# Retention with q, k, v and scores as pairs of fp16 halves, and its tiles in another order among the gate tiles

## The diff under test

q and k are summed into a float32 buffer by GpSimd, copied as fp16 by ScalarE, and the low halves come from a GpSimd subtraction. v is written as fp16 by ScalarE from PSUM, and VectorE writes the low half. Masked scores go through a ring of three float32 buffers: VectorE writes, ScalarE copies the high half, GpSimd subtracts for the low half. The 16 meta tokens' operands are stacked in one tile of 80 partitions (v: high at 0, low at 32, high at 64; scores: high at 0, high at 32, low at 64), so that one matmul adds their three products. The sums of squares stay float32. The order of tiles on TensorE becomes the list RETENTION.

```diff
+RETENTION = (("S", 0), ("S", 1), ("GR", 0), ("O", 0), ("S", 2), ("GR", 1), ("O", 1), ("N", 0), ("S", 3), ("O", 2), ("N", 1),
+             ("O", 3), ("N", 2), ("GR", 2), ("N", 3), ("GR", 3), ("GR", 4), ("GR", 5), ("GR", 6), ("GR", 7))
...
 # GpSimd
             for i in range(8):
                 pool.wait_ge(S["rot_mul"], i + 1)
-                nc.gpsimd.tensor_tensor(qk[:, i, :], rot[0][:, :], rot[1][:, :], ALU.add).then_inc(S["rot_ready"], 1)
+                if i >= 2:
+                    pool.wait_ge(S["qk_lo"], i - 1)
+                nc.gpsimd.tensor_tensor(qs[i % 2][:, :], rot[0][:, :], rot[1][:, :], ALU.add).then_inc(S["rot_sum"], 1)
+                if i:
+                    qk_low(i - 1)      # waits for qk_hi, then qkp low = qs - qkp high
...
+            for hh in range(HEADS):
+                for k in range(1, NT):
+                    n = hh * NT + k
+                    pool.wait_ge(S["sc_hi"], n + 1)
+                    nc.gpsimd.tensor_tensor(scp[hh % 2][:, k - 1, 1, :], s32[n % 3][:, :], scp[hh % 2][:, k - 1, 0, :], ALU.subtract).then_inc(S["sc_lo"], 1)
 # ScalarE
             for hh in range(HEADS):
                 act.wait_ge(S["mask_arg"], hh + 1)
                 nc.scalar.activation(mask[:, hh, :], marg[0][:, :], ACT.Exp).then_inc(S["mask_ready"], 1)
-                if hh < 3:
-                    raw_hi(C_Q + 3 + hh)
+                for i in (2 * hh, 2 * hh + 1):
+                    act.wait_ge(S["rot_sum"], i + 1)
+                    nc.scalar.activation(qkp[:, i, 0, :], qs[i % 2][:, :], ACT.Copy).then_inc(S["qk_hi"], 1)
+                    if hh < 3 and i % 2 == 0:
+                        raw_hi(C_Q + 3 + hh)
...
+            score_high(0)
+            score_high(1)
+            gate_silu(0)
+            out_rows(0)
+            score_high(2)
+            gate_silu(1)
+            out_rows(1)
+            norm_root(0)
+            score_high(3)
...
 # VectorE
-            raw_lo(C_V + 2)
-            raw_lo(C_V + 3)
-            raw_lo(C_V + 4)
-            raw_lo(C_V + 5)
+            for c in range(4):
+                raw_lo(C_V + 2 + c)
+                for k, (_, p) in enumerate(TS):
...
+                    nc.vector.scalar_tensor_tensor(lo, pair(j, 0, CW, p), 1.0 / W_S, hi, ALU.mult, ALU.subtract).then_inc(S["v_split"], 1)
...
+            def scores(hh):
+                for k, (s0, p) in enumerate(TS):
+                    n, j = hh * NT + k, AT[("S", hh, k)]
+                    dve.wait_ge(S["tile_done"], j + 1)
+                    if n >= 3:
+                        h3, k3 = divmod(n - 3, NT)
+                        dve.wait_ge(S["sc_hi"], n - 2)
+                        if k3:
+                            dve.wait_ge(S["sc_lo"], (NT - 1) * h3 + k3)
...
+                    nc.vector.scalar_tensor_tensor(s32[n % 3][0:p, :], full(j, 0, p), DK ** -0.5,
+                                                   mask[0:p, hh, U0 - s0:U0 - s0 + T], ALU.mult, ALU.mult).then_inc(S["sc_ready"], 1)
...
             for hh in range(HEADS):
+                scores(hh)
+            raw_lo(C_GR + 2)
+            og(0)
+            yain_product(0)
...
 # TensorE
+            for step, a in RETENTION:
+                if step == "S":
                     for k, (s0, p) in enumerate(TS):
-                        n = begin(("S", hh, k))
-                        end(wide(n, p, [(qk[:, 4 + hh, s0:s0 + p], qk[:, hh, :])]))
+                        n = begin(("S", a, k))
+                        end(wide(n, p, three([qkp[:, 4 + a, q, s0:s0 + p] for q in range(2)], [qkp[:, a, q, :] for q in range(2)])))
...
+                        terms = [(vx[0:80, c:c + 128], scx[a % 2][0:80, :])]
+                        for k in range(NT - 1):
+                            terms += three([vp[:, k, q, c:c + 128] for q in range(2)], [scp[a % 2][:, k, q, :] for q in range(2)])
+                        end(wide(n, 128, terms))
```

More of the change, by code:

```diff
@@ L140, in job_list @@
         for k in range(NT):
-            add(("V", c, k), "v_evac", c * NT + k + 1)
-    for h in range(HEADS + 1):
-        if h < HEADS:
+            add(("V", c, k), "v_split", c * NT + k + 1)
+    for step, a in RETENTION:
+        if step == "S":
             for k in range(NT):
-                add(("S", h, k), "sc_ready", h * NT + k + 1)
-        if h >= 1:
+                add(("S", a, k), "sc_ready", a * NT + k + 1)
+        elif step == "O":
             for j in range(2):
[L148 to L151, removed]
+                add(("O", a, j), "sq_ready", 2 * (2 * a + j) + 2)
+        elif step == "N":
+            add(("N", a), "rms_root", a + 1)
+        else:
+            add(("GR", a), "silu_ready", a + 1)
     for c in range(4):
@@ L207 @@
         "z_skip z_mul p_sub p_sum p_hi p_dup p_lo p_low y_done yb_prod yb_hi yb_split "
-        "dec_exp dec_ln dec_neg mask_arg mask_ready rot_mul rot_a rot_ready v_evac sc_ready sq_ready rms_root rms_inv "
+        "dec_exp dec_ln dec_neg mask_arg mask_ready rot_mul rot_a rot_sum qk_hi qk_lo pads_two v_hi v_dup v_split sc_ready sc_hi sc_dup sc_lo sc_lox sq_ready rms_root rms_inv "
         "silu_ready og_ready yain_prod yain_hi yain_split gate_ready mix_a mix_b mix_sum mix_hi mix_split h2_ready "
@@ L339, in build @@
         mask = sb("mask", [128, HEADS, UW], F32, TOP + 24896)
+        qs = [sb(f"qs{i}", [128, T], F32, TOP + 16960 + 2112 * i) for i in range(2)]
+        s32 = [sb(f"s32_{i}", [128, T], F32, at) for i, at in enumerate((TOP + 8512, TOP + 10624, TOP + 21184))]
+        tbr = [sb(f"tbr{i}", [128, T], F32, TOP + 16960 + 2112 * i) for i in range(2)]
+        sgr = [sb(f"sgr{i}", [128, T], F32, YA + 16896 + 2112 * i) for i in range(2)]
         qk = sb("qk", [128, 8, T], F32, TOP + 39744)
-        v = sb("v", [128, NT, D], F32, TOP + 56640)
-        sc = [sb(f"sc{i}", [128, NT, T], F32, TOP + 77120 + 10560 * i) for i in range(2)]
+        qkp = sb("qkp", [128, 8, 2, T], F16, TOP + 39744)
+        vp = sb("vp", [128, NT - 1, 2, D], F16, TOP + 56640)
+        vx = sb("vx", [128, D], F16, TOP + 73024)
+        scp = [sb(f"scp{i}", [128, NT - 1, 2, T], F16, TOP + 77120 + 9504 * i) for i in range(2)]
+        scx = [sb(f"scx{i}", [128, T], F16, TOP + 85568 + 9504 * i) for i in range(2)]
         marg = [sb(f"marg{i}", [128, UW], F32, TOP + 77120 + 3712 * i) for i in range(2)]
@@ L508, in _, with qk_low @@
                     nc.gpsimd.tensor_tensor(psp[:, f, 1, :], tz[0][:, :], psp[:, f, 0, :], ALU.subtract).then_inc(S["p_lo"], 1)
+            pool.wait_ge(S["y_done"], 8)
+            for t in scx:
+                nc.gpsimd.memset(t[:, :], 0.0).then_inc(S["pads_two"], 1)
+            def qk_low(i):
+                pool.wait_ge(S["qk_hi"], i + 1)
+                nc.gpsimd.tensor_tensor(qkp[:, i, 1, :], qs[i % 2][:, :], qkp[:, i, 0, :], ALU.subtract).then_inc(S["qk_lo"], 1)
             for i in range(8):
                 pool.wait_ge(S["rot_mul"], i + 1)
-                nc.gpsimd.tensor_tensor(qk[:, i, :], rot[0][:, :], rot[1][:, :], ALU.add).then_inc(S["rot_ready"], 1)
+                if i >= 2:
[3 more added lines that the diff above has]
+                    qk_low(i - 1)
+            pool.wait_ge(S["mask_arg"], HEADS)
+            nc.gpsimd.memset(vx[:, :], 0.0).then_inc(S["pads_two"], 1)
+            qk_low(7)
+            for hh in range(HEADS):
[3 more added lines that the diff above has]
+                    nc.gpsimd.tensor_tensor(scp[hh % 2][:, k - 1, 1, :], s32[n % 3][:, :], scp[hh % 2][:, k - 1, 0, :], ALU.subtract).then_inc(S["sc_lo"], 1)
             pool.wait_ge(S["tile_done"], AT[("YA", KD - 1)] + 1)
@@ L710, in _, with score_high, out_rows @@
                     if c == 0 and k == 0:
[L711 to L714, removed]
+                        act.wait_ge(S["pads_two"], 3)
+                    cols = slice(CW * c, CW * c + CW)
+                    to = vp[:, k - 1, 0, cols] if k else vx[0:p, cols]
+                    nc.scalar.activation(to, pair(j, 0, CW, p), ACT.Copy, scale=1.0 / W_S).then_inc(S["v_hi"], 1)
+                    if k == 0:
+                        nc.scalar.activation(vx[64:64 + p, cols], pair(j, 0, CW, p), ACT.Copy, scale=1.0 / W_S).then_inc(S["v_dup"], 1)
+            def score_high(hh):
+                if hh >= 2:
+                    act.wait_ge(S["tile_done"], AT[("O", hh - 2, 1)] + 1)
+                for k, (_, p) in enumerate(TS):
+                    n = hh * NT + k
+                    act.wait_ge(S["sc_ready"], n + 1)
+                    to = scp[hh % 2][:, k - 1, 0, :] if k else scx[hh % 2][0:p, :]
+                    nc.scalar.activation(to, s32[n % 3][0:p, :], ACT.Copy).then_inc(S["sc_hi"], 1)
+                    if k == 0:
+                        nc.scalar.activation(scx[hh % 2][32:32 + p, :], s32[n % 3][0:p, :], ACT.Copy).then_inc(S["sc_dup"], 1)
+            def out_rows(hh):
                 for j2 in range(2):
@@ L717, in _, with norm_root @@
                     act.wait_ge(S["tile_done"], j + 1)
```

(125 more changed lines are left out.)

## The program it belongs to

```python
xn = rms_norm(h, norm1_g[l])               # h: 16 meta tokens + 512 tokens, 1024 features
proj = xn @ w_in[l]
q, k, v, g_ret, u_hy, gate_a, gate_b = jnp.split(proj, offs, axis=-1)
q = rotary(q.reshape(B, T, 4, 128), pos)
k = rotary(k.reshape(B, T, 4, 128), pos) * 128 ** -0.5
v = v.reshape(B, T, 4, 256)
o = bidir_retention(q, k, v, log_sigmoid(decay_fwd), log_sigmoid(decay_bwd))
#   = ((q k^T) * mask) v for each head, with mask = exp(-decay * distance)
o = head_rms_norm(o, ret_head_norm_g[l]).reshape(B, T, 1024)
y_a = (jax.nn.silu(g_ret) * o) @ w_ret_out[l]
...                                        # Hyena branch y_b, gates, w_o, 16 experts, final norm
```

## Where the time went without the edit

| | |
|---|---|
| median of three runs | 1776.96 us |
| profiled execution | 1777.41 us, span 1775.6 us |
| TensorE matmul busy | 1535.4 us (86%) |
| VectorE busy | 1309.7 us (74%) |
| ScalarE busy | 1019.0 us (57%) |
| GpSimd busy | 285.8 us (16%) |
| granted TensorE clock, mean | 0.943 |

### Its profile

One profiled execution on the slowest core, in us unless ns is written; L12 is line 12 of the kernel. 1 busy time (PEld: TensorE's weight loads), 2 busy tenths in 40 slices (PEclk: granted clock), 3 DMA queues, 4 the chain that ended last, 5 costly groups with the idle time before them and its releaser, 6 DMA issues.

```text
span 1775.6 us, 44903 instructions
## 1 busy us (share of the span) xinstructions
PE 1535.4 (86%) x20486; PEld 1194.8 (67%) x20486; DVE 1309.7 (74%) x790; ACT 1019.0 (57%) x649; POOL 285.8 (16%) x140
## 2 busy tenths in 40 slices
PE   5989989999999999966888988798779878978875
PEld 3756756877688888766676767576757665766552
DVE  6856756833443234376999999999999999999983
ACT  4432432331233232366887777777787787787773
POOL 2233233100000100332074001100110111011100
PEclk9999999999999999978999989899899989989987
DMA  9300402230019341347999999999999999999993
GB/s 319 119 1 16 157 25 72 72 95 24 1 69 335 108 133 48 130 164 287 417 427 415 429 424 422 423 429 422 424 422 430 423 422 423 429 422 423 422 409 108
DMA packets 81428, 476.69 MB, mean 268 GB/s; under 512 B 5222, under 2 KB 50792, under 8 KB 56009
## 3 DMA queue, kind: packets, MB, share of 16 engines
q1 hardware_dynamic: 78829, 470.31, 65.2%
q0 software_dynamic: 1968, 4.92, 1.4%
q10 hardware_dynamic: 556, 0.32, 0.1%
HBM read 464.78 MB, written 10.75 MB: 268 GB/s over the span
## 4 chain that ended last, share of the span: by engine, by line
PE 35%; DMA 31%; DVE 17%; ACT 9%; issue 7%; POOL 1%; SPq 0%; ACTq 0%; DVEq 0%; POOLq 0%
PE ps_all L1336 24%; DMA slot<-in_w_exp_down 15%; DMA slot<-in_w_exp_gate 12%; DVE wl L1271 10%; ACT wh L826 6%; PE ps_all L1359 3%; DMA slot<-in_w_exp_up 2%; PE ps_all L1465 2%; PE ps_all L1503 1%; DVE wsp L905 1%; PE ps_all L1417 1%; DMA h_rows<-ye,tok 1%; ACT wsp L575 1%; PE ps_all L1680 1%; DVE tmz L1046 1%
## 5 line engine op out<-in xcount | busy, mean ns | idle before, releaser
L1271 DVE SCALAR_TENSOR_TENSOR wl<-slot,wh 128x4096 f16<-128x4096 f32 x184 | 815.2, 4459 | 51.9 <-ACT wh L826 51.6
L826 ACT ACTIVATE wh<-slot 128x4096 f16<-128x4096 f32 x184 | 664.1, 3616 | 181.7 <-DMA slot<-in_w_exp_down 66.6
L1680 PE MATMUL ps_all<-xcur,wl 128*128 128x66 f16 x4096 | 414.1, 197 | 140.6 <-ACT hid L834 107.8
L1680 PEld LDWEIGHTS ps_all<-xcur,wl 128*128 128x128 f16 x4096 | 394.5, 102 | 142.9 <-ACT hid L834 106.8
L1681 PE MATMUL ps_all<-xcur,wh 128*128 128x66 f16 x4096 | 413.6, 198 | 2.7 <-issue 2.6
L1682 PE MATMUL ps_all<-xcur,wh 128*128 128x66 f16 x4096 | 413.3, 200 | 1.5 <-issue 1.5
L1681 PEld LDWEIGHTS ps_all<-xcur,wh 128*128 128x128 f16 x4096 | 394.7, 100 | 4.7 <-issue 4.5
L1682 PEld LDWEIGHTS ps_all<-xcur,wh 128*128 128x128 f16 x4096 | 394.7, 100 | 2.9 <-issue 2.9
L1336 PE MATMUL ps_all<-xnt,wsp 128*128 128x272 f16 (+1 forms) x2688 | 309.5, 277 | 2.1 <-POOL xnt L478 1.8
L1336 PEld LDWEIGHTS ps_all<-xnt,wsp 128*128 128x128 f16 x2688 | 262.7, 98 | 47.9 <-issue 3.8
L548 POOL DMA_INDIRECT h_rows<-ye,tok x16 | 104.7, 6544 | 796.8 <-ACT ye L843 796.8
(11 more groups left out here) (267 smaller groups left out, 1650.7 us busy)
## 6 DMA issues: line engine op xcount, KB each, us to landing
slot<-in_w_exp_gate SPq DMA_DIRECT2D x64, 2048.0 KB, 21.0
slot<-in_w_exp_up SPq DMA_DIRECT2D x64, 2048.0 KB, 21.2
slot<-in_w_exp_down SPq DMA_DIRECT2D x64, 2048.0 KB, 21.3
raw<-in_w_in SPq DMA_DIRECT2D x32, 1024.0 KB, 6.0
raw<-in_w_ret_out SPq DMA_DIRECT2D x4, 1024.0 KB, 11.8
raw<-in_w_hy_out SPq DMA_DIRECT2D x4, 1024.0 KB, 8.2
raw<-in_w_o SPq DMA_DIRECT2D x4, 1024.0 KB, 5.0
win_t<-in_c_win SPq DMA_DIRECT2D x2, 1280.0 KB, 7.7
```

The costliest lines, as they stand in the source:

```text
L826: nc.scalar.activation(wh[c % RING][:, :], slot[(c + 2) % SLOTS][:, :], ACT.Copy, scale=W_S).then_inc(S["w_hi"], 1)
L1271: nc.vector.scalar_tensor_tensor(wl[c % RING][:, :], slot[(c + 2) % SLOTS][:, :], W_S, wh[c % RING][:, :], ALU.mult, ALU.subtract).then_in ...
L1680: nc.tensor.matmul(dst, lo, xcur[:, k, 0, :], start=k == 0 and t % TIL == 0, stop=False, skip_group_check=True)
```

## Timing with the edit

Faster: a run takes 0.93% less time than it did.

The changed kernel takes 1760.45 us (median of four runs, 1759.43 to 1764.33) against 1777.63 us before: a ratio of 0.9907, with a 95% interval from 0.9890 to 0.9924, so 17.2 us less.

A forecast was written before the change was run, and what follows sets the result against it. The prediction took TensorE to set the pace of retention and the projections behind it. A gain of 25.5 us less 3.5 us of waits and 5.7 us in rotation gave 16.3 us, so 1760.5 us, between 1750 and 1772.

The forecast's parts named there:

- Main cause: Retention on TensorE: 70.7 us of float32 passes and waits go, 45.1 us of mostly fp16 matmuls come, a gain of 25.5 us.
- New waits in retention: TensorE in retention: loses 1.5 us ahead of the first gate tile and 2 us at the fourth head's scores, 3.5 us.
- The rotation stage: Rotation, paced by VectorE: three mask steps lose about 1.3 us each, three weight splits start behind a 0.61 us copy; 5.7 us.
- That nothing behind retention takes the gain back: Stages behind retention: they start earlier as they stand and take back none of the gain.
- The slower outcome: Retention and gate tiles: waits lower TensorE's clock, half of 88 us at half speed adds 44 us, about 1805 us; slower 0.08.

## Looking back

### Why the prediction was right, and where it was not

**Main cause: right.** The prediction said that TensorE's own passes make up retention and that three fp16 products cost less than one float32 product. They do: a float32 product is two passes, 0.484 us together in the kernel before, and in the changed kernel the 24 fp16 matmuls of an output tile take 2.70 us, so three products take 0.34 us; in the output tiles the meta tokens, stacked, take one matmul for all three. Retention without its gate tiles fell from 70.7 to 47.6 us. With q, k, v and scores in fp16 halves and the order of tiles left as it was, it was 52.2 us (the kernel 1763.89 us, against 1777.64 before and 1760.45 with both parts of the change); with the new order alone, in float32, it was 65.8 us (the kernel 1773.86 us). So within retention the halves bring 18 us and the order 5 us, which is what the four waits of 1.25 us for the squares had cost. With a fourth product, low times low, added to the changed kernel, TensorE had 104 matmuls more, worth 11.7 us, and the kernel took 10.1 us more: the other engines do not set the pace.

**New waits in retention: right in kind, too large.** 1.5 us ahead of the first gate tile and 2 us at the fourth head's scores were foreseen; they were 0.7 us (0.28 and 0.40) and 1.3 us (0.15 and 1.16). The second is mostly, as forecast, a PSUM bank that waits for a square root. The matmuls themselves take the other 45.6 us, where 45.1 was forecast.

**The rotation stage: wrong.** The prediction took 5.7 us for it: three of VectorE's mask steps (two operations each) lengthened by a second operation per tile on GpSimd, and weight splits, in which VectorE writes the low fp16 half of a weight, that start behind an added copy on ScalarE. From VectorE's first rotation operation to the matmul that its last one releases it was 39.45 us and is 39.11 us: nothing. The timeline of the changed kernel shows why (POOL is GpSimd, DVE is VectorE):

```profile
336.94 0.70 DVE L1204 TENSOR_SCALAR marg<-utab,dec 128x928 f32<-128x928 f32 x1
336.99 1.81 POOL L531 TENSOR_TENSOR qs<-rot,rot 128x528 f32<-128x528 f32 x1 [1.13 <-DVE rot L1216]
337.68 2.10 DVE L1205 SCALAR_TENSOR_TENSOR marg<-utab,dec,marg 128x928 f32<-128x928 f32 x1
338.77 2.07 POOL L525 TENSOR_TENSOR qkp<-qs,qkp 128x528 f16<-128x528 f32 x1
...
341.96 1.31 POOL L531 TENSOR_TENSOR qs<-rot,rot 128x528 f32<-128x528 f32 x1 [1.12 <-DVE rot L1216]
...
343.17 2.29 DVE L985 SCALAR_TENSOR_TENSOR wsp<-raw,wsp 128x2048 f16<-128x2048 f32 x1 [1.28 <-ACT wsp L605]
343.23 3.28 POOL L525 TENSOR_TENSOR qkp<-qs,qkp 128x528 f16<-128x528 f32 x1
...
364.49 1.19 POOL L525 TENSOR_TENSOR qkp<-qs,qkp 128x528 f16<-128x528 f32 x1
```

GpSimd's added subtraction, 1.19 us alone, stretches to 2.07 and 3.28 us beside VectorE's steps and ends 1.06 and 1.05 us behind them: it came second, and so it waited, not VectorE. The Trainium skill, "SBUF — State Buffer", section "SBUF: two separate sides", says that where a VectorE instruction has two inputs in SBUF and GpSimd's reads SBUF, whichever starts first gets the port pair that they share for the whole instruction; the trace agrees for these two. VectorE does lose to GpSimd's sum, which both kernels have: the second operation of a mask step takes 2.10 us behind it, 1.18 us otherwise. In the kernel before, two of the four mask steps went that way, and in the other two the first operation took 1.85 us instead of 0.70; in the changed kernel all four went that way. So a mask step costs 2.8 to 3.0 us in both. The added copy delays each weight split by 0.53 us (its wait grew from 0.75 to 1.28 us), but the split then starts when GpSimd's sum is all but over and ahead of its subtraction, and takes 2.29 us. In the kernel before it met the sum halfway:

```profile
341.40 1.32 POOL L511 TENSOR_TENSOR qk<-rot,rot 128x528 f32<-128x528 f32 x1 [3.15 <-DVE rot L1136]
342.07 2.80 DVE L905 SCALAR_TENSOR_TENSOR wsp<-raw,wsp 128x2048 f16<-128x2048 f32 x1 [0.75 <-ACT wsp L575]
```

**The start of the v tiles: missed.** The prediction had no term for it. The first low half of v now stands on VectorE behind a weight split, and that one behind ScalarE's copies of q and k. The fifth v tile needs the bank that this low half frees: 2.7 us of wait, and 1.7 us in matmuls at the lower clock behind it. With the first low halves of v put ahead of the split, the way to the first score tile was 3.8 us shorter and the wait 0.57 us; the kernel took 1757.71 us, 2.7 us less by the medians, with intervals that overlap.

**That nothing behind retention takes the gain back: nearly.** The projections behind retention took 165.1 us in both kernels, but the first 96 matmuls of the output projection w_o took 12.64 us instead of 10.97, at a granted clock of 0.87 instead of 1.00.

**The slower outcome** that was named, a TensorE clock that falls through retention, did not come: the granted clock is 1.00 from 415 to 516 us.

The total of 1760.5 us met the measured 1760.45 us partly by luck: a cost of 5.7 us in the rotation stage that did not exist stands in for one of 4.2 us ahead of the first score tile, nearly all at the v tiles, and 1.7 us at w_o. Retention itself gained 23.1 us where 22.0 was forecast, and the gain of the whole is 17.2 us and not 16.3, from a kernel before that took 1777.63 us beside the changed one and 1776.96 us when the prediction was made. The prediction's own terms, added exactly, give 16.4 and 1760.6 us.

### What to carry to other kernels

Where TensorE paces a stage in float32, three fp16 products are worth counting out from the durations in a chain of matmuls: here 0.34 us against 0.484 us. Retention lost only 2.0 us of that to waits for the other engines, but the first score tile came 4.2 us later, nearly all of it by the conversion of v, so the saving did not reach the whole kernel in full. A step inserted between a projection's matmuls and the release of its bank has to be followed through its engine's program order: one low half behind a 2.8 us weight split cost 2.7 us of wait and 1.7 us of lower clock. An added GpSimd operation that meets VectorE on SBUF costs the chain little where VectorE's instruction is under way first, as here, where the subtraction waited. The recorded starts show who comes second only when they lie well apart: in the kernel before, mask operations recorded 0.04 us ahead of GpSimd's sum took 0.70 us in two cases (the sum 1.81 us) and 1.85 us in the other two (the sum 1.30 us).

### What was not expected of the hardware

A wait of the same 2.96 us ahead of w_o was followed by 96 matmuls in 10.97 us in two of the six profiles (granted clock 1.00) and in 12.43 to 12.64 us in the other four (0.87 or 0.88), with no change in that stage or in TensorE's 165 us of projections ahead of it. The two are the kernels with the old order of tiles, in float32 and in halves; the four are those with the new order. The times fit this: by the medians the new order brought 3.8 us in float32 and 3.4 us with the halves, where retention alone gained 4.9 and 4.6. But there is one profile of each kernel, so it is not shown that the order does it, and why such a wait is followed by the lower of the two levels, 1.2 and 2.4 GHz, in one kernel and not in the other stays open.
